# Running the first two tiles of five projections in turn, quarter by quarter, and moving the column sums of three norms

### What does this kernel compute?

```python
def rmsnorm_2(x, w):
    xf = x.astype(jnp.float32)
    y = xf * lax.rsqrt(jnp.mean(xf * xf, axis=-1, keepdims=True) + EPS)
    return (y * w.astype(jnp.float32)).astype(x.dtype)
...
        # block 1, second layer
        y = sgu_mixer(jax.nn.gelu(u), jax.nn.gelu(v), ...)
        out = (y * jax.nn.silu(gate)) @ sgu_w_out[j]              # sgu_out
    x = x + out
    return rmsnorm(x, final_g)
...
    # block 2
        h = rmsnorm_2(x, norm1_w[i])                              # norm1
        proj = jnp.einsum("bsd,de->bse", h, w_in[i])              # xbc, dt, z, ...
        ...
        mixed = jnp.concatenate([y_ssd, y_ret], axis=-1)
        x = x + jnp.einsum("bse,ed->bsd", mixed, w_out[i])        # out_ssd, out_ret
        h = rmsnorm_2(x, norm2_w[i])                              # norm2
        a = jax.nn.silu(jnp.einsum("bsd,df->bsf", h, w_gate[i]))  # gu0 ...
...
    # block 3
        yb = (jax.nn.silu(c) * jax.nn.silu(zb)) @ w_pw2[i] + b_pw2[i]
        merged = jax.nn.sigmoid(g_a) * ya + jax.nn.sigmoid(g_b) * yb
        x = x + merged @ w_out[i]                                 # out3
        ple_gate = jax.nn.sigmoid(rmsnorm_3(x, ple_norm_g[i]) @ w_ple_gate[i])
```

### What was edited?

The first two tiles of sgu_out, out_ret, yb and out3 are no longer made one after the other: TensorE runs slices 0 and 1 of the first, slices 0 and 1 of the second, slices 2 and 3 of the first, and so on. The first two tiles of xbc go the same way, with the spread of its second factor ahead of the last quarter of the second tile. In the three deferred norms, the column sums move from ahead of the last quarter of the first tile to ahead of the second quarter of the second tile, and the spread from ahead of the second to ahead of the last quarter of the second tile.

```diff
+PAIRED = ("sgu_out", "out_ret", "yb", "out3")
...
+        def pe_pair(pe, name):
+            for part in range(4):
+                for s in range(2):
+                    pe_tile(pe, name, 0, s, part=part)
+
         def project_pe(pe, name, first=0):
             n = plan.p[name]["n"]
+            if name in PAIRED and not first:
+                pe_pair(pe, name)
+                first = 2
             tail = 2 if name in LAST_READER else 0
...
         def norm_deferred_pe(pe, name, stage):
             b = plan.nb[name]
             for part in range(4):
-                if part == 3:
-                    sum_pe(pe, b, 0, nsq[0])
                 pe_tile(pe, stage, 0, 0, part=part)
             for part in range(4):
                 if part == 1:
+                    sum_pe(pe, b, 0, nsq[0])
+                if part == 3:
                     spread_pe(pe, b, 0, nsq[1], SEQ)
                 pe_tile(pe, stage, 0, 1, part=part)
...
-            pe_tile(pe, "xbc", 0, 0)
-            spread_pe(pe, plan.nb["norm1"], 1, nrs, 0)
-            pe_tile(pe, "xbc", 0, 1)
+            for part in range(4):
+                pe_tile(pe, "xbc", 0, 0, part=part)
+                if part == 3:
+                    spread_pe(pe, plan.nb["norm1"], 1, nrs, 0)
+                pe_tile(pe, "xbc", 0, 1, part=part)
```

### Where does the old version spend its time?

One profiled execution on the slowest core, in us unless ns is written; L12 is line 12 of the kernel. 1 busy time (PEld: TensorE's weight loads), 2 busy tenths in 40 slices (PEclk: granted clock), 3 DMA queues, 4 the chain that ended last, 5 costly groups with the idle time before them and its releaser, 6 DMA issues.

```text
span 3974.2 us, 44216 instructions
## 1 busy us (share of the span) xinstructions
PE 3697.3 (93%) x17330; PEld 2994.1 (75%) x17330; DVE 2166.8 (55%) x2115; ACT 893.8 (22%) x995; POOL 1141.6 (29%) x505
## 2 busy tenths in 40 slices
PE   7788999999999999998999999979999799989996
PEld 5677878877787887776788888866688688867875
DVE  7698541275843663545421221354289988866534
ACT  3344121121122331211210000112322122224221
POOL 0000433333333222223343443422122121123432
PEclk9989999999999998999999999998999899999998
DMA  3234313351136545533111111113334356664311
GB/s 127 74 80 121 95 42 116 111 169 43 37 127 147 160 137 140 144 93 111 43 47 48 47 48 48 46 23 112 130 120 139 111 158 172 167 209 152 98 51 53
DMA packets 536657, 407.18 MB, mean 102 GB/s; under 512 B 33192, under 2 KB 496424, under 8 KB 536512
## 3 DMA queue, kind: packets, MB, share of 16 engines
q1 hardware_dynamic: 476112, 289.74, 26.7%
q10 hardware_dynamic: 60400, 115.46, 7.8%
HBM read 286.81 MB, written 115.97 MB: 101 GB/s over the span
## 4 chain that ended last, share of the span: by engine, by line
PE 72%; DVE 16%; DVEq 4%; issue 3%; DMA 2%; ACT 2%; POOLq 1%; SPq 0%; POOL 0%; ACTq 0%
PE proj_ps L443 61%; DVE WORK L1112 5%; DVE Hlo L604 1%; DVE AUX L687 1%; PE mix_ps L1295 1%; PE mix_ps L2131 1%; PE mix_ps L2130 1%; ACT stage L471 1%; DVE Hlo L606 1%; PE mix_ps L708 1%; DVEq L685 1%; DVEq L550 1%; PE mix_ps L1442 1%; PE proj_ps L1453 1%; POOLq L413 1%
## 5 line engine op out<-in xcount | busy, mean ns | idle before, releaser
L443 PE MATMUL proj_ps<-Hhi,w_hi 128*128 128x512 f32 x4144 | 1329.1, 402 | 124.3 <-DVE Hlo L604 69.4
L443 PE MATMUL proj_ps<-Hlo,w_hi 128*128 128x512 f32 x4144 | 1289.3, 392 | 0.0
L443 PE MATMUL proj_ps<-Hhi,w_lo 128*128 128x512 f32 x4144 | 1286.7, 392 | 0.0
L411 POOL TENSOR_TENSOR w_hi<-w_raw,zero_col 128x1024 fp32r<-128x1024 f32 (+2 forms) x225 | 424.8, 1888 | 2200.9 <-PE proj_ps L443 1673.4
L443 PEld LDWEIGHTS proj_ps<-Hhi,w_hi 128*128 128x128 f32 x4144 | 772.3, 190 | 326.9 <-issue 89.0
L443 PEld LDWEIGHTS proj_ps<-Hlo,w_hi 128*128 128x128 f32 x4144 | 785.7, 190 | 168.7
L443 PEld LDWEIGHTS proj_ps<-Hhi,w_lo 128*128 128x128 f32 x4144 | 784.1, 189 | 167.5
L414 POOL TENSOR_TENSOR w_lo<-w_raw,w_hi 128x1024 fp32r<-128x1024 f32 (+2 forms) x225 | 579.1, 2574 | 32.0
L1112 DVE SCALAR_TENSOR_TENSOR WORK<-WORK,param_cols 128x1024 f32<-128x1024 f32 x240 | 369.1, 1538 | 18.8
L401 POOL TENSOR_TENSOR w_lo<-w_raw,w_hi 128x1024 fp32r<-128x1024 f32 x48 | 135.4, 2821 | 559.5 <-ACT w_hi L395 559.5
L471 ACT ACTIVATE stage<-proj_ps 128x1024 f32<-128x1024 f32 x104 | 122.0, 1173 | 620.8 <-PE proj_ps L443 619.9
(11 more groups left out here) (419 smaller groups left out, 3603.6 us busy)
## 6 DMA issues: line engine op xcount, KB each, us to landing
w_raw<-in_w_in SPq DMA_DIRECT2D x101, 512.0 KB, 4.5
w_raw<-in_sgu_w_in SPq DMA_DIRECT2D x24, 512.0 KB, 3.9
w_raw<-in_w_out SPq DMA_DIRECT2D x24, 512.0 KB, 4.3
w_raw<-in_w_gate SPq DMA_DIRECT2D x22, 512.0 KB, 3.9
w_raw<-in_w_up SPq DMA_DIRECT2D x22, 512.0 KB, 3.8
w_raw<-in_s_w_in SPq DMA_DIRECT2D x16, 512.0 KB, 4.2
WORK<-mid_acs SPq DMA_DIRECT2D x8, 1024.0 KB, 17.0
mid_qkv<-stage ACTq DMA_DIRECT2D x16, 512.0 KB, 5.2
```

The lines of the kernel that those rows point to most:

```text
L411: nc.gpsimd.tensor_tensor(whi[slot][:, 0:kt, :], w, zero_col[:, 0:1].unsqueeze(2).to_broadcast([P, kt, P]), ALU.add)
L443: mm = nc.tensor.matmul(ps[:, h * HALF:(h + 1) * HALF], a[slot][:, k, :], b[:, k, h * HALF:(h + 1) * HALF], start=(k == 0 and n == 0), sto ...
```

### How fast was the old version?

| | |
|---|---|
| time, median of 3 runs | 3979.28 us (3974.26 to 3979.71) |
| the profiled execution: its own time, its span | 3975.89 us, 3974.2 us |
| TensorE matmul busy | 3697.3 us, 93% of the span |
| VectorE, GpSimd, ScalarE busy | 2166.8, 1141.6, 893.8 us |
| TensorE in the chain that ended last | 72% of the span, L443 alone 61% |
| one tile of 48 matmuls in the chain | 10.9 us |
| matmuls of L443 waiting for a low part (L604), all | 69.4 us, 33 times |
| first tile of xbc on TensorE | begins at 995.33 us, its last matmuls begin at 1012.73 us |
| mean granted clock | 0.966 |

### What did the forecast say?

TensorE was taken to bound every stage touched. Norms 17, out_ret 5 and xbc 4 us gained, less 9 us lost in the other pairs, make 17 us, rounded down to 16: 3963 us, range 3956 to 3973 us.

### What happened to the run time?

About level: a run takes 0.26% less time than it did.

| | before | after |
|---|---|---|
| median | 3979.49 us (8 runs, 3974.26 to 3983.04) | 3969.4 us (8 runs, 3964.9 to 3972.87) |
| ratio to before | | 0.9974, 95% interval 0.9963 to 0.9985 |
| profiled execution: time, span | 3975.89 us, 3974.2 us | 3966.4 us, 3964.7 us |
| TensorE matmul busy | 3697.3 us | 3693.6 us |

The kernel became 10.1 us faster, 0.26%, clear of the noise. The page of after hardly differs: the work is the same, and only its order has changed. (The kernel's lines have moved down: L443 is now L444, and what lay behind the new function has moved by nine.)

The account below looks back on a forecast made before the run.

Parts of the forecast that it names:

- The norms: Three deferred norms: filled wait ahead of the sums and a clock that stays up give 5.8 us each, 17 us.
- Pairing in out_ret and xbc: First two tiles there: pairing fills waits for slices arriving every 2.5 us; gains 5 us in out_ret, 4 us in xbc.
- The forecast wait of 2 us for the third tile's weights: In out_ret: GpSimd needs 4.5 us from the first tile's end, the second ends 2.7 us later; TensorE waits 2 us.
- likewise: In xbc: the same reasoning as for out_ret, leaving a gain of 4 us.
- The other three pairs: sgu_out, yb, out3: second tile needs the PSUM slot of the stage before; with the weights wait, 9 us lost.
- the three terms: Losses from waits for slot and weights: 2.5 us in sgu_out, 1.5 us in yb, 5 us in out3.
- little had idled before: In sgu_out, yb and out3: TensorE idled little before the change; stated with their losses of 2.5, 1.5 and 5 us.
- The rival, a gain given back behind the stages: Norms gain nothing, out_ret and xbc gains vanish in VectorE waits, 9 us losses stay: 3988 us; slower given 0.04.

### Why was the prediction right in way and range, and missed a term?

The kernel was forecast at 3963 us, between 3956 and 3973, and took 3969.4 us, 10.1 us less than before (ratio 0.9974, interval 0.9963 to 0.9985). A gain of 16 us had been forecast, with a chance of 0.80 that it would be over 0.2%; it was 0.26%, with an interval that reaches down to 0.15%.

**The main cause of the measured gain** is the move of the column sums and the spread in the three deferred norms. With this move alone the kernel took 3962.7 us, 16.9 us less than before (ratio 0.9962, interval 0.995 to 0.9973). The paired tiles on top of it are a loss of 6.7 us in sum: in the traces, xbc and out_ret gain 4.3 and 5.5 us, while sgu_out, yb and out3 lose 3.7, 3.6 and 8.1 us. With these three put back the kernel took 3954.9 us, 14.5 us less than with the full change.

**The norms: 17 us forecast, 16.0 us in the trace.** The forecast for each was that the wait of 3.77 us ahead of the sums would shrink to about 1 us, that the clock, which fell behind that wait, would stay up, and that 0.7 us would come back at the third tile. In the trace of after, around norm2, the wait was 1.09 us, the granted clock behind it 1.00 instead of 0.62, the third tile's wait 0.25 us, and the three stages gained 5.2, 5.3 and 5.5 us. The second tile ended 5.8 us sooner and not 6.6 us, as the spread and the quarter behind it took 4.7 us (1910.31 to 1915.04 us), where 1.3 and 2.7 us had been counted. The larger part of the gain is the clock: with the order of before, and matmuls without use in the wait, the kernel took 3970.2 us (ratio 0.9979, interval 0.9968 to 0.9989), and each of the three stages gained 3.2 us, with no useful work started sooner.

**Pairing in out_ret and xbc: 5 and 4 us forecast, 5.5 and 4.3 us in the trace.** In out_ret operand slices arrive 2.5 us apart or more, a slice costs 1.36 us for one tile and 2.7 us for two, so the second tile fills the waits of the first. The forecast wait of 2 us for the third tile's weights was 1.80 us in out_ret. In xbc, where "likewise" was said, there was none: there the spread stands between the end of the first tile and that of the second, the two ends lie 4.5 us apart (1016.33 and 1020.82 us), and GpSimd was ready in that time.

**The other three pairs: a loss of 9 us forecast, 15.4 us in the trace. This is the step that missed.** The mechanism was the forecast one. In sgu_out TensorE waited 8.59 us (7.9 us forecast), in out3 5.85 us (6 us forecast), until VectorE had emptied the PSUM slot that the second tile needs; yb's third tile waited 2.59 us for its weights. But these losses were summed from waits alone, "2.5 us in sgu_out, 1.5 us in yb and 5 us in out3", at the full clock, though the same prediction had counted the clock in the norms.

As waits the three terms were right. TensorE waited 10.4 us in sgu_out against 8.4 before, 5.35 us in yb against 3.61, and 7.65 us in out3 against 2.77: 2.0, 1.7 and 4.9 us more, 8.6 us in all. The other 6.8 us (1.7, 1.9 and 3.2 us) lie beside the waits, and that is the miss.

- In out3 the granted clock was 0.59 and 0.60 in the 4 us behind the two waits. With matmuls without use in the first wait the clock was 1.00 behind both, and the stage lost 5.2 us instead of 8.1. So an experiment shows it here.
- In yb and out3 the trace can also be summed: TensorE's busy time in each half microsecond, times what the granted clock lacked to 1, is an estimate of the time lost to the clock. It gives 1.7 us in yb and 3.1 us in out3, and nothing in either stage before the change. No experiment held the clock of yb up while its wait stayed.
- In sgu_out the same sum gives 4.1 us, against 1.5 us before. But 1.7 us of it lie ahead of the first tile, behind a wait of 2.29 us of another kind, and come in the same place when only the norms are changed (the granted clock was 0.50 from 863 to 865 us in both). With matmuls added in out3 alone, the full change ran with the clock at 1.00 there, and sgu_out still lost 3.8 us: 2.8 us more of waits, and 3.2 us lost to the clock instead of 1.5. So the clock fits the rest here too, but no experiment held it up in this stage.

It was also said that little had idled before in these stages. That holds for yb and out3 (3.6 and 2.8 us), not for sgu_out, where TensorE had waited 8.4 us for slices; the pair could not use this time, since it needed the slot first.

**The rival, a gain given back behind the stages**, with 3988 us, fell. Its conditions did not come: the clock stayed up behind the norms' waits, and the third tile waited only 0.25 us behind the late spread. The lead of 16.4 us that the kernel has behind norm2 is the same 700 us later, and the stages add up: in the trace their changes sum to -10.4 us, the medians give -10.1 us.

**Pairing itself costs next to nothing.** With the second tile of out3 joining only after three quarters of the first, and the first tile of yb ending two quarters ahead of the second, the kernel took 3957.9 us, 19.8 us less than the kernel before took beside it (3977.6 us), and both stages were level with before. And in the full change out3, less its waits and the estimated loss to the clock, takes the same 33.0 us as before.

### What carries over to other kernels?

Before two accumulations are run in turn, look up for the second one when its PSUM slot is emptied and its weights are ready, and for the third one how long the preparation of its weights takes from the end of the first: all three could be worked out from the trace of before. Let the second one join once its slot is free, and let the first one end that long before the second. Price each wait of TensorE with the clock behind it: a wait of 3.8 us cost another 3.2 us here, and the largest gain of this change came from a wait that was mostly filled.

### What was not expected of the hardware?

- The clock can fall behind a gap much shorter than the norm's 3.77 us. Behind 2.59 us in yb it was 0.66 for 5 us, and behind 1.80 us in out3 0.60 for 4 us, though TensorE had been busy for 20 us ahead of that gap. But it does not always: behind the same wait of 1.80 us in out_ret it stayed at 1.00, and so it did in out3 in both kernels that changed what stood ahead of it (matmuls in the first wait; the second tile joining late). In the kernel before it stayed at 1.00 behind 2.77 us in out3. Ahead of sgu_out a wait of 2.3 us left it at 1.00 in the kernel before and was followed by 0.50 after the change. What decides this is open; it was not tried.
- Work without use can pay: 48 matmuls that compute nothing made the kernel before 9.5 us faster.
- Profiles of two kernels drift apart where nothing differs. By the first changed stage all kernels were 0.9 to 2.6 us behind the profile of before, and between 3516 and 3629 us, ahead of yb, three of them lost 3.3 to 4.4 us, one lost 1.9 us and two kept their place to 0.2 us. So a single span says less than a stage. Most stages that were left alone agree to 0.5 us, but not all: with the norms alone changed, out_ret took 2.2 us more than before, with an estimated 5.6 us lost to the clock instead of 2.1.
